# x tiles 5 to 10 loaded in both layouts, with the norm roots, constants and orders of the first phase rearranged

## What was changed

- Tiles 0 to 4 of x are turned on TensorE as before. Tiles 5 to 10 are loaded twice: as rows (for the sums of squares) and as columns (laid out by the host), from which ScalarE takes the high and VectorE the low part directly. The ring of x has six buffers in place of three.
- Sums of squares of tiles 3 and 4 go to VectorE. The inverse roots of tiles 0 to 4 are refined on GpSimd, those of tiles 5 to 10 on VectorE (four and two batches, in place of five on VectorE).
- The rotation angles are computed first of all. Five small constants come in one load. The gains of queries and keys are multiplied together in the 48 dimensions that aren't rotated, so that the keys are scaled in 16 dimensions alone. Two masks arrive as bf16, without a conversion on VectorE.
- The steps through the group-A chunks and unit 0 are in a new order; in the later units the last norm of the keys of the unit before, its turns and a norm of queries stand one or two gaps later, and the two weight pieces stand together in one gap.

```diff
+ROTATED = 2 * ROPE_HALF
-X_RING = 3
-X_BATCHES = ((0, 2), (2, 4), (4, 6), (6, 9), (9, TILES))
+X_BATCHES = ((0, 1), (1, 2), (2, 4), (4, 5), (5, 8), (8, TILES))
+POOL_BATCHES = 4
+TURNED = LOCAL_TILES
+X_LOADS = [("rows", j) for j in range(TURNED)] + [(k, j) for j in range(TURNED, TILES) for k in ("columns", "rows")]
+X_RING = 6
+SUMMED_DVE = (3, 4)
...
-    for c in range(1, CHUNKS_A):
-        steps += [("chunk", c, 0)] + turn_x(c + 2)
-        if c in (2, 3):
-            steps += [("piece", c), ("chunk", c, 1), ("read", c), ("squares", c + 2)]
-        else:
-            steps += [("squares", c + 2), ("chunk", c, 1), ("read", c)]
-        if c in (1, 3):
-            steps.append(("x_inv", (c + 1) // 2))
-        steps.append(("angles", c))
+    begin, rest = turn_x(0)
+    steps = [("angles",), ("rope",), ("tables",), ("weigh", 0), ("weigh", 1)]
+    steps += [("scale", 0), ("scale", 1), ("begin", 0), ("begin", 1), begin, ("warm",), ("chunk", 0, 0), ("warm",)]
+    steps += [("piece", 0), ("piece", 1), rest, ("warm",), ("squares", 0), turn_x(1)[0], ("chunk", 0, 1)]
+    steps += [("x_inv", 0), turn_x(1)[1], ("weigh", 2)]
+    steps += [("chunk", 1, 0), ("read", 0), ("squares", 1)] + turn_x(2) + [("x_inv", 1), ("squares", 2), ("chunk", 1, 1)]
+    steps += [("squares", 3), ("read", 1), ("squares", 4)]
+    steps += [("chunk", 2, 0)] + turn_x(3) + [("x_inv", 2), ("weigh", 3), ("piece", 2), ("chunk", 2, 1), ("read", 2), ("x_inv", 3)]
+    steps += [("chunk", 3, 0)] + turn_x(4) + [("piece", 3), ("weigh", 4), ("chunk", 3, 1), ("read", 3)]
+    steps += [("chunk", 4, 0), ("x_split", 5), ("weigh", 5), ("constants",), ("chunk", 4, 1), ("read", 4), ("squares", 5)]
...
         if u == 0:
-            for k in range(4):
-                g[2 * k + 1] += turn_x(7 + k) + [("squares", 7 + k)]
+            for k, j in enumerate(range(TURNED + 1, TILES)):
+                g[2 * k + 2] += [("x_split", j), ("squares", j)]
...
-            g[12] += turn_group("k_a", 0, 0)
-            g[15] += turn_group("k_a", 0, 3)
-            g[17] += turn_group("q", 0, 0, 1)
-            spread(g, 19, 25, attention_beats(items(0, "a")))
+            g[9] += turn_group("k_a", 0, 0)
+            g[11] += turn_group("k_a", 0, 3)
+            g[14] += turn_group("q", 0, 0, 1)
+            spread(g, 17, 25, attention_beats(items(0, "a")))
         else:
-            norms[0] = ("k_b", before, 8)
+            norms[1] = ("k_b", before, 8)
-            g[6] += turn_group("k_b", before, 8)
+            g[8] += turn_group("k_b", before, 8)
-            for b in range(2):
-                g[b].insert(0, ("piece", 4 + 4 * u + b))
+            g[0] += [("piece", 4 + 4 * u + b) for b in range(2)]
...
+            def split_x(j):                                                # ScalarE
+                x_arrived(act, "columns", j)
+                columns = x_tile("columns", j).rearrange("p (k n) -> p k n", n=P)
+                nc.scalar.activation(xT_hi[:, j, :, :], columns, ACT.Copy).then_inc(x_hi_done, 1)
...
+            def x_inverse(b):                                              # GpSimd
+                for j in range(*X_BATCHES[b]):
+                    summed(pool, j)
+                nc.gpsimd.tensor_scalar(var, x_ss[:, cols], 1.0 / D, EPS, ALU.mult, ALU.add).then_inc(x_var_done, 1)
+                pool.wait_ge(x_root_done, b + 1)
+                link(nc.gpsimd.tensor_tensor(tmp, root, root, ALU.mult))
+                link(nc.gpsimd.tensor_tensor(tmp, tmp, var, ALU.mult))
+                link(nc.gpsimd.tensor_scalar(tmp, tmp, -0.5, 1.5, ALU.mult, ALU.add))
+                nc.gpsimd.tensor_tensor(x_inv[:, cols], tmp, root, ALU.mult).then_inc(x_inv_done, 1)
...
+            def split_x(j):                                                # VectorE
+                dve.wait_ge(x_hi_done, j - TURNED + 1)
+                columns = x_tile("columns", j).rearrange("p (k n) -> p k n", n=P)
+                nc.vector.tensor_tensor(xT_lo[:, j, :, :], columns, xT_hi[:, j, :, :].bitcast(F32), ALU.subtract) \
+                    .then_inc(x_lo_done, 1)
...
-                if kind == "kv_a" or (kind == "kv_b" and u == 0 and t >= CHUNKS_A):
+                if kind == "kv_a":
                     freed(pe, ("turn_x", t, half))
+                elif kind == "kv_b" and u == 0 and t >= TURNED:
+                    pe.wait_ge(x_lo_done, t - TURNED + 1)
...
+            "x_columns_in": x_core.reshape(TILES, P, kt, P)[TURNED:].transpose(0, 3, 2, 1).reshape(-1, P, kt * P),
```

More of the change, by code:

```diff
@@ L72 @@
 PIECES_1 = IN_PIECES + OUT_PIECES + EARLY_MLP
-X_RING = 3
-X_BATCHES = ((0, 2), (2, 4), (4, 6), (6, 9), (9, TILES))
+X_BATCHES = ((0, 1), (1, 2), (2, 4), (4, 5), (5, 8), (8, TILES))
[4 more added lines that the diff above has]
+SUMMED_DVE = (3, 4)
+SUMMED_ACT = tuple(j for j in range(TILES) if j not in SUMMED_DVE)
 MIX_TILES = (8, 9)
@@ L280, in schedule @@
         for at, group in norms.items():
-            g[at].insert(int(at == 0), ("norm", GROUP_AT[group]))
-            g[at + 1].insert(int(at == 0), ("norm_root", GROUP_AT[group]))
+            g[at].insert(0, ("norm", GROUP_AT[group]))
+            if u and at == 6:
+                g[8].insert(1, ("norm_root", GROUP_AT[group]))
+            else:
+                g[at + 1].insert(0, ("norm_root", GROUP_AT[group]))
         if u + 1 < UNITS:
@@ L377, in split_phase @@
         sq = sb("squares", [P, 8, HD])
-        last_out = slice(HEADS_A * HD + 2 * (UNITS - 1) * HD, HEADS_A * HD + 2 * UNITS * HD)
-        rot = [mix[:, t, last_out] for t in range(Q_TILES)]
+        rot = sb("rot", [P, 2, 8 * ROPE_HALF])
         cos = sb("cos", [P, TILES, ROPE_HALF])
@@ L387, in split_phase @@
         attn_gains = sb("attn_gains", [P, KT])
[L388 to L391, removed]
+        head_rows = sb("head_rows", [P, 4 * HD + HEADS_A])
+        gains = head_rows[:, 0:4 * HD].rearrange("p (g d) -> p g d", d=HD)
+        neg_sink = head_rows[:, 4 * HD:]
+        x_ss, x_var, x_ln, x_root, x_inv, x_tmp = (
+            sb(f"x_{k}", [P, TILES]) for k in ("ss", "var", "ln", "root", "inv", "tmp"))
         g_ss, g_var, g_ln, g_root, g_inv, g_tmp = (sb(f"g_{k}", [P, NORMS, 8]) for k in
@@ L397, in split_phase @@
         turns = sq[:].rearrange("p h d -> p (h d)")[:, 0:TILES * ROPE_HALF].rearrange("p (t d) -> p t d", d=ROPE_HALF)
-        near_raw = v_b[:, 1].rearrange("p t n -> p (t n)")[:, 0:NEAR_W]
-        a_raw = mix[:, 1, 0:a_mask.shape[1]]
+        x_ring = [probs[k][:, 0:D] for k in range(PROBS)] + [mix[:, t, :] for t in range(Q_TILES)]
+        x_ring.append(v_b[:, 1].rearrange("p t n -> p (t n)")[:, 0:D])
+        dve_junk = v_b[:, 0].rearrange("p t n -> p (t n)")[:, 0:D]
         junk = pT[:].rearrange("p b n -> p (b n)")
@@ L449, in pT_free @@
             else:
-                eng.wait_ge(x_sumsq, TILES)
+                eng.wait_ge(x_sumsq, len(SUMMED_ACT))
         def kv_chunks(c):
@@ L460, in freed, with x_tile, inverted, summed @@
             eng.wait_ge(t_free[tu % 2], tu // 2 + 1)
-        def x_tile(j):
-            return probs[j % X_RING][:, 0:D]
+        def x_tile(*load):
+            return x_ring[X_LOADS.index(load) % X_RING]
+        def inverted(eng, t):
+            b = x_batch(t)
+            if b < POOL_BATCHES:
+                eng.wait_ge(x_inv_done, b + 1)
+            else:
+                eng.wait_ge(x_inv_late, b - POOL_BATCHES + 1)
+        def summed(eng, j):
+            if j in SUMMED_DVE:
+                eng.wait_ge(x_sumsq_dve, SUMMED_DVE.index(j) + 1)
+            else:
+                eng.wait_ge(x_sumsq, SUMMED_ACT.index(j) + 1)
+        def x_arrived(eng, *load):
+            n = X_LOADS.index(load)
+            eng.wait_ge(x_landed[n % X_RING], 16 * (n // X_RING + 1))
         def last_turn(gi):
@@ L574, in _, with load_x @@
         def _(sp):
[L575 to L580, removed]
+            def load_x(*load):
+                n = X_LOADS.index(load)
+                if n >= X_RING:
+                    kind, j = X_LOADS[n - X_RING]
+                    if kind == "rows":
+                        summed(sp, j)
+                    else:
+                        sp.wait_ge(x_lo_done, j - TURNED + 1)
+                    if j < TURNED:
+                        sp.wait_ge(t_done, use["turn_x", j, 1] + 1)
+                kind, j = load
+                sp.dma_start(x_tile(*load), x[j] if kind == "rows" else x_columns[j - TURNED]) \
+                    .then_inc(x_landed[n % X_RING], 16)
             def load_w(w):
@@ L592, in _ @@
                     sp.dma_start(stage[:, w, cols], w_in[w][:, cols]).then_inc(w_sems[w], 16)
-                sp.dma_start(x_tile(0)[:, cols], x[0][:, cols]).then_inc(x_sem, 16)
-            load_x(1)
-            load_x(2)
+                sp.dma_start(x_tile("rows", 0)[:, cols], x[0][:, cols]).then_inc(x_sem, 16)
+            load_x("rows", 1)
+            load_x("rows", 2)
             load_w(2)
-            load_x(3)
+            load_x("rows", 3)
```

(100 more changed lines are left out.)

73 lines of the change are left out of this document (34 added, 39 removed).

## The computation

```python
def reference(x, positions, attn_norm_gain, w_in, ...):
    cos, sin = rope_tables(positions)
    h = x
    for layer in range(DEPTH):                       # DEPTH = 1
        hn = rms_norm(h, attn_norm_gain[layer])
        proj = hn @ w_in[layer]                      # 1024 -> 2304 columns
        qa, ka, va, qb, kb, vb = jnp.split(proj, SPLITS, axis=-1)
        ...
        qa = apply_partial_rope(rms_norm(qa, q_norm_a[layer]), cos, sin)
        ka = apply_partial_rope(rms_norm(ka, k_norm_a[layer]), cos, sin)
        qb = apply_partial_rope(rms_norm(qb, q_norm_b[layer]), cos, sin)
        kb = apply_partial_rope(rms_norm(kb, k_norm_b[layer]), cos, sin)
        oa, _ = banded_attention(qa..., ka, va, WINDOW_A - 1, sinks_a[layer]...)
        ob = dilated_attention(qb, kb, vb)           # patterns (128,1), (512,4), (2048,16)
        mix = jnp.concatenate([oa..., ob...], axis=-1)
        h = h + mix @ w_out[layer]
        hn = rms_norm(h, mlp_norm_gain[layer])
        h = h + jnp.square(jax.nn.relu(hn @ w_up[layer])) @ w_down[layer]
    return h
```

## Where the time went without the edit

| | before |
|---|---|
| median of 3 runs | 524.62 us (520.5 to 532.62) |
| time of the profiled execution | 521.1 us |
| its span (slowest core, core 2) | 519.3 us |
| TensorE matmul busy | 495.8 us (95%) |
| VectorE busy | 311.8 us (60%) |
| ScalarE busy | 250.7 us (48%) |
| GpSimd busy | 131.6 us (25%) |
| DMA | 57.59 MB, mean 111 GB/s |
| granted clock of the cores | 0.995 to 0.999 |

### Profiler output for the unedited kernel

How to read it: one execution, slowest core, us unless ns; L and a number is a source line. 1 busy time by engine, 2 the same in 40 slices (tenths; PEclk the granted TensorE clock), 3 DMA queues, 4 the chain that set the end, 5 groups by cost and what they waited for, 6 DMA issues and landing times. The chain is left out here.

```text
span 519.3 us, 9599 instructions; the slowest of 8 cores (516.1 to 519.3 us)
## 1 busy us (share of the span) xinstructions
PE 495.8 (95%) x3667; PEld 466.7 (90%) x3667; DVE 311.8 (60%) x608; ACT 250.7 (48%) x472; POOL 131.6 (25%) x260
## 2 busy tenths in 40 slices
PE   7979999989999899999998999999999999999996
PEld 7878998989999899989998798898899899899985
DVE  2587758586446773477857655465655555555553
ACT  3577744545336352356554443355454554544450
POOL 1311499580833715335404300000000000000000
PEclk9999999999999999999999999999999999999999
DMA  6565602120002110022230041176656655665622
GB/s 164 201 178 164 213 1 82 45 80 22 21 0 82 43 42 1 1 81 83 82 103 22 2 162 42 44 264 184 198 163 201 187 180 179 195 194 167 203 80 82
DMA packets 17469, 57.59 MB, mean 111 GB/s; under 512 B 2832, under 2 KB 2832, under 8 KB 17424
## 3 DMA queue, kind: packets, MB, share of 16 engines
q1 hardware_dynamic: 17424, 56.97, 34.7%
HBM read 55.92 MB, written 1.05 MB: 110 GB/s over the span
## 5 line engine op out<-in xcount | busy, mean ns | idle before, releaser
L1059 PE MATMUL proj_ps<-w_hi,xT_hi 128*128 128x256 f32 x456 | 133.2, 292 | 3.5 <-DVE v_a L891 1.9
L1061 PE MATMUL proj_ps<-w_hi,xT_lo 128*128 128x256 f32 x456 | 128.8, 283 | 0.0
L1060 PE MATMUL proj_ps<-w_lo,xT_hi 128*128 128x256 f32 x456 | 128.8, 282 | 0.0
L1278 DVE TENSOR_TENSOR w_lo<-w_stage,w_hi 128x1024 fp32r<-128x1024 f32 x60 | 73.5, 1226 | 31.5 <-ACT w_hi L1255 31.5
L1059 PEld LDWEIGHTS proj_ps<-w_hi,xT_hi 128*128 128x128 f32 x456 | 87.0, 191 | 4.9 <-issue 2.5
L1060 PEld LDWEIGHTS proj_ps<-w_lo,xT_hi 128*128 128x128 f32 x456 | 87.1, 191 | 0.2
L1061 PEld LDWEIGHTS proj_ps<-w_hi,xT_lo 128*128 128x128 f32 x456 | 87.0, 191 | 0.0
L1255 ACT ACTIVATE w_hi<-w_stage 128x1024 fp32r<-128x1024 f32 x60 | 63.2, 1054 | 30.3 <-PE s_ps L1327 28.6
L1176 PE MATMUL up_ps<-xT_hi,w_hi 128*128 128x256 f32 (+1 forms) x272 | 76.6, 282 | 0.5 <-PEq L347 0.3
L1178 PE MATMUL up_ps<-xT_hi,w_lo 128*128 128x256 f32 (+1 forms) x272 | 76.5, 281 | 0.0
L1177 PE MATMUL up_ps<-xT_lo,w_hi 128*128 128x256 f32 (+1 forms) x272 | 76.5, 281 | 0.0
(11 more groups left out here) (130 smaller groups left out, 931.2 us busy)
## 6 DMA issues: line engine op xcount, KB each, us to landing
w_stage<-w_up_in SPq DMA_DIRECT2D x32, 512.0 KB, 4.0
w_stage<-w_down_in SPq DMA_DIRECT2D x32, 512.0 KB, 4.6
w_stage<-w_in_in SPq DMA_DIRECT2D x16, 512.0 KB, 4.4
probs<-x_in SPq DMA_DIRECT2D x10, 512.0 KB, 5.2
w_stage<-w_out_in SPq DMA_DIRECT2D x8, 512.0 KB, 3.4
w_stage<-w_in_in SPq DMA_DIRECT2D x4, 256.0 KB, 7.2
own_rows<-x_in SPq DMA_DIRECT2D x2, 512.0 KB, 5.7
layer_out<-y SPq DMA_DIRECT2D x4, 256.0 KB, 2.2
```

Of the source, the lines that this page charges most:

```text
L1059: nc.tensor.matmul(out, xT_hi[:, t, k, :], hi[:, :, k, :], start=(k == 0), stop=False)
L1060: nc.tensor.matmul(out, xT_hi[:, t, k, :], lo[:, :, k, :], start=False, stop=False)
L1061: ins = nc.tensor.matmul(out, xT_lo[:, t, k, :], hi[:, :, k, :], start=False, stop=(k == KT - 1))
L1278: nc.vector.tensor_tensor(w_lo[:, slot, :], stage[:, k % STAGES_2, :], w_hi[:, slot, :].bitcast(F32), ALU.subtract).then_inc(w_lo_done, 1)
```

## Forecast, written ahead of the run

TensorE, busy 95% of the span, was taken as the bound. 7.2 + 3 - 1 = 9 us off the profiled 521.1 us gave about 512.5 us, taken as 513.5 us for the median, range 507 to 521 us.

## On the chip

The kernel now needs 1.4% less time.

| | before | after |
|---|---|---|
| median in the comparison | 528.62 us (4 runs) | 514.53 us (4 runs) |
| ratio, with its 95% interval | 1 | 0.9863 (0.9828 to 0.9897) |
| time of the profiled execution | 521.1 us | 515.11 us |
| its span, slowest core | 519.3 us | 513.3 us |
| mean span of the eight cores | 518.2 us | 510.9 us |

On the 521 us of the kernel before, the ratio comes to 7.1 us, 1.4%.

The account below looks back on a forecast made before the run.

Parts of the forecast that it names:

- 48 transposes are worth 7.2 us, all on the path that sets the end: First 120 us, TensorE: dropping eight transposes for each of tiles 5 to 10, 0.15 us each, saves 7.2 us.
- About 3 us of the waits back, less 1 us for new ones: Group-A stretch: about 3 of 5.3 us waiting for PSUM blocks and values returns; GpSimd roots and new waits cost 1 us.
- The forecast's rival: Unit 0: GpSimd scales pieces between other waits, weights come over 10 us late, kernel takes 526 us; chance of slower 0.04.
- The loads did have room: DMA: there is room for 3 MB more of loads, since from 65 to 78 us it moves 1 GB/s.

## Afterwards

### Why the prediction was off

The forecast was 513.5 us, 2.1% under the median of before that it knew, from 9 us as the sum (521.1 less 9 is 512.1 us, not the 512.5 us it wrote); measured was 514.53 us, and by the ratio 7.1 us, 1.4%. The direction and the range held. That the sum came this close is luck: its term for the transposes was 5.1 us too large and what it had for the rest 3.0 us too small, more than half of it for a part that it did not have at all.

The main cause of the measured gain is the new order of the first 117 us, with the new places of roots and sums, and not the transposes. The work that TensorE still had ahead of it at 117 us (busy time, mean of the eight cores) was 390.3 us before and 384.9 us after, 5.4 us less. With the old order and places put back and the columns kept it was 388.4 us, so that 3.4 us of the 5.4 us go with order and places; with all tiles turned on TensorE and the new order kept it was 386.5 us, so that 1.5 us go with the columns. A further 1.8 us came between 117 and 300 us.

- **"48 transposes are worth 7.2 us, all on the path that sets the end" is the step that failed, in both halves.** The size: with tiles 5 to 10 turned again TensorE's busy time rose 4.4 us (494.9 against 490.6 us, means of the eight cores), 0.09 us for each transpose and not 0.15 us. The 0.15 us were busy time that reaches under the next matmul, as in this group of eight in the kernel before (timeline of core 2):

```profile
53.93 1.23 PE L1020 MATMUL t_ps<-ident,probs 128*128 128x128 f32 x8 [0.45 <-DVE xT_lo L877]
54.91 0.36 PE L1059 MATMUL proj_ps<-w_hi,xT_hi 128*128 128x256 f32 x1
```

Here 1.23 us for eight is 0.15 us each; up to the start of the next matmul it is 0.98 us, 0.12 us each. The path: of the 4.4 us only 2.1 us reached the time (ratio 0.9904 with all tiles turned, 0.9863 with columns; the two intervals just overlap, the mean spans over all runs, 512.9 and 510.8 us, do not). TensorE is 95% busy over the kernel, but in the first 100 us it waits for VectorE, ScalarE and GpSimd between chunks, and taking the turns out raised its idle time from 17.7 to 20.3 us.

- **"About 3 us of the waits back, less 1 us for new ones" was too small.** With all tiles turned, the rest of the change alone gained 5.0 us (ratio 0.9904) and took 4.7 us of TensorE's 22.4 us of waiting. With the columns, but the old order and the old places of roots and sums, the gain was 2.6 us (0.995). Put against the forecast's 2 us, the new order and places gave 3.4 us of TensorE's work by 117 us with the columns there (from 388.4 to 384.9 us), and with all small parts but no columns 3.9 us (from 390.3 to 386.5 us). Order and places were not told apart from each other, and the early angles, the single load of constants and the bf16 masks were not undone alone.
- **A part of the gain was not in the forecast at all.** In units 1 to 3 the turns of heads waited for GpSimd. Moving the norms and turns of the keys later removes this wait; shortening the key gains from 64 to 16 dimensions alone leaves 0.5 us of 2.0 us. Undoing either alone changed nothing that the intervals show, undoing both lost 3.0 us and took TensorE's busy time from 117 to 300 us from 179.5 back to 177.7 us. This part is inside the 5.0 us above, and most of it inside the 2.6 us.
- **The new waits were there, larger than the 1 us taken for them.** The forecast's rival had GpSimd deliver the weights of unit 0 late. One piece of them came late, but not from GpSimd: it had that piece (piece 5 of w_in) scaled at 40.2 us. ScalarE, which worked through its steps in the order of the list, reached it at 44.1 us, behind the logarithm of a key norm that waited 3.5 us for VectorE. TensorE stood for 2.9 us on every core. With that one step moved ahead of the norm the kernel took 510.82 us, 10.0 us less than before: the order of the change gave away 2.8 us. A second wait, 0.8 to 2.6 us for the turned queries, went when a key norm was put behind them, but the time stayed (ratio 0.9854).
- **The loads did have room**, though the stretch named for it, from 65 to 78 us, was not where they ran: from 52 to 65 us the DMA share was 0.99 at 306 GB/s, and TensorE was busy 12.77 of 13 us. The wait for the late piece went when one step was moved, with the same loads.

### What to carry to other kernels

The worth of work taken off the busiest engine is its busy time less what falls into that engine's waits; measure both by putting the work back alone, since the whole-kernel busy share says little about the stage. When one list orders all engines, follow each piece of data through every engine for the gap between "ready" and "taken up": ScalarE took its steps in the order of the list and stood idle for 3.2 us while piece 5 was ready. So a step that waits for another engine (here the logarithm of a norm) must not stand ahead of one whose data is ready and whose consumer is near. And undo parts together as well as one by one: two parts that each remove most of the same wait look worthless when undone singly.

### What the runs showed of the hardware

**The clock after a wait.** After the same wait of 2.9 us, the granted clock from 39 to 52 us was 0.87 to 0.90 on six cores and 1.00 on two. Core 2, one of the two, in the timeline:

```profile
46.26 0.39 PE L1133 MATMUL proj_ps<-w_hi,xT_hi 128*128 128x256 f32 x1 [2.90 <-DVE w_lo L914]
46.48 0.28 PE L1134 MATMUL proj_ps<-w_lo,xT_hi 128*128 128x256 f32 x1
46.60 0.28 PE L1135 MATMUL proj_ps<-w_hi,xT_lo 128*128 128x256 f32 x1
```

Its matmuls start 0.12 us apart at once, while those of core 7 started 0.21 us apart, the lower of the clock's two levels (1.2 and 2.4 GHz). A window of 13 us at a mean of 0.87 is at most 1.7 us of full-speed work lost; core 7 did 65 matmuls in it, core 2 did 78. The slowest core of after had two such stretches (39 to 52 and 65 to 78 us), cores 2 and 3 none, and their spans were 513.3 against 509.4 and 509.2 us. Shorter waits did it too. With all tiles turned the wait was 2.1 us, and the clock from 39 to 52 us was 0.87 on four cores; on core 0 the matmuls went on 0.12 us apart for 0.9 us and then 0.21 us apart. In the kernel before, five cores waited 1.9 to 2.0 us for values near 28 us; the clock from 26 to 39 us was 0.87 on three of them and 1.00 on two, and on core 1 it fell 1.3 us after the wait. With piece 5 early, where the longest wait from 39 to 52 us was 1.2 us, no core's clock fell there. The Trainium skill, in "TensorE: Matmul & The Clock Gate", section "What's actually happening", says that the throttled state is the default and activity releases it; the traces agree in that the fall came with an idle stretch or within 1.3 us of its end in the timelines named here, and show that the same stretch did not bring it on every core.

**VectorE beside GpSimd.** The split of a 128x1024 piece (two operands in SBUF) took VectorE 1.21 us when GpSimd was idle, and more while GpSimd scaled a piece of the same size, as on core 7 of after:

```profile
29.49 1.90 POOL L808 TENSOR_TENSOR w_stage<-w_stage,attn_gains 128x1024 f32<-128x1024 f32 x1
```

```profile
29.90 2.57 DVE L914 TENSOR_TENSOR w_lo<-w_stage,w_hi 128x1024 fp32r<-128x1024 f32 x1
...
40.87 1.21 DVE L914 TENSOR_TENSOR w_lo<-w_stage,w_hi 128x1024 fp32r<-128x1024 f32 x1
```

The first of these overlaps the scaling and takes twice as long as the second, during which GpSimd does nothing. The Trainium skill, in "GPSIMD Engine Reference", section "1. Specifications", states that GpSimd's way into SBUF is shared with VectorE and that instructions of VectorE with two SBUF inputs contend; these rows agree. No run here moved the scaling alone, so what this overlap cost the kernel stays open.
